# Down tiles kept whole in fp32 and multiplied in two 64-column halves of the array

**Trace summary.** How to read it: one execution, slowest core, us unless ns; L and a number is a source line. 1 busy time by engine, 2 the same in 40 slices (tenths; PEclk the granted TensorE clock), 3 DMA queues, 4 the chain that set the end, 5 groups by cost and what they waited for, 6 DMA issues and landing times.

```text
span 404.7 us, 4845 instructions; the slowest of 8 cores (397.9 to 404.7 us)
## 1 busy us (share of the span) xinstructions
PE 372.9 (92%) x1712; PEld 259.3 (64%) x1712; DVE 331.3 (82%) x470; ACT 267.2 (66%) x334; POOL 69.8 (17%) x89
## 2 busy tenths in 40 slices
PE   7999999999999999999999999599899988787674
PEld 5988687868788887576686776255555645444341
DVE  0675886979896328988889879989999999999992
ACT  2475635597858157877779596627689978772933
POOL 1010030411323004005041032000000232422240
PEclk9999999999999999999999999969999999999989
DMA  7994494506161205383695685967999999999101
GB/s 216 329 254 185 179 305 144 209 11 245 69 259 42 104 15 208 104 296 121 211 307 186 221 298 217 336 203 223 320 338 356 343 344 345 307 300 300 70 2 26
DMA packets 13220, 86.48 MB, mean 214 GB/s; under 512 B 1459, under 2 KB 2115, under 8 KB 3212
## 3 DMA queue, kind: packets, MB, share of 16 engines
q1 hardware_dynamic: 12566, 85.64, 63.4%
q10 hardware_dynamic: 630, 0.53, 0.5%
HBM read 85.37 MB, written 0.26 MB: 212 GB/s over the span
## 4 chain that ended last, share of the span: by engine, by line
DVE 47%; PE 41%; issue 5%; ACT 4%; DVEq 0%; ACTq 0%; POOL 0%; POOLq 0%
DVE w_lo L902 26%; PE bank L1354 6%; PE bank L1349 5%; PE bank L1350 5%; PE bank L1424 5%; PE bank L1428 5%; PE bank L1425 5%; DVE u_c L1267 4%; PE bank L1332 3%; DVE xc L1035 2%; ACT w_hi L567 2%; DVE u_c L1258 1%; DVE l L1059 1%; PE bank L1477 1%; DVE yf L1278 1%
## 5 line engine op out<-in xcount | busy, mean ns | idle before, releaser
L902 DVE TENSOR_TENSOR w_lo<-w_raw,w_hi 128x2048 fp32r<-128x2048 f32 x77 | 174.1, 2283 | 12.2 <-ACT w_hi L567 12.2
L567 ACT ACTIVATE w_hi<-w_raw 128x2048 fp32r<-128x2048 f32 x74 | 139.5, 1908 | 2.2 <-PE bank L1354 2.1
L1349 PE MATMUL bank<-w_hi,h_hi 128*66 128x512 f32 (+1 forms) x144 | 57.8, 402 | 0.0
L1350 PE MATMUL bank<-w_hi,h_lo 128*66 128x512 f32 (+1 forms) x144 | 56.6, 393 | 0.0
L1424 PE MATMUL bank<-h_hi,w_hi 128*128 128x512 f32 x128 | 51.4, 402 | 0.0
L1425 PE MATMUL bank<-h_lo,w_hi 128*128 128x512 f32 x128 | 50.4, 393 | 0.0
L548 POOL TENSOR_TENSOR u_y<-u_c 128x128 f32<-128x128 f32 x11 | 23.8, 2163 | 115.9 <-ACT u_c L841 115.9
L1354 PE MATMUL bank<-w_lo,h_hi 128*66 128x512 f32 (+1 forms) x144 | 39.4, 395 | 1.0 <-DVE w_lo L902 0.9
L525 POOL TENSOR_TENSOR k_t<-k_t,f_t 128x445 f32<-128x445 f32 x8 | 8.3, 1038 | 168.1 <-DVE f_t L1015 168.1
L1349 PE MATMUL bank<-w_hi,g_hi 128*66 128x512 f32 x88 | 34.8, 396 | 0.3 <-issue 0.3
L1350 PE MATMUL bank<-w_hi,g_lo 128*66 128x512 f32 x88 | 34.6, 394 | 0.0
(11 more groups left out here) (195 smaller groups left out, 591.7 us busy)
## 6 DMA issues: line engine op xcount, KB each, us to landing
w_raw<-weights_dram SPq DMA_DIRECT2D x77, 1024.0 KB, 7.0
x_in<-x_dram SPq DMA_DIRECT2D x4, 512.0 KB, 11.7
lru_w<-lru_w_dram SPq DMA_DIRECT2D x1, 1024.0 KB, 18.5
v_own<-v_tm ACTq DMA_DIRECT2D x2, 132.0 KB
x<-x_dram SPq DMA_DIRECT2D x1, 264.0 KB
g_post<-gains_dram SPq DMA_DIRECT2D x1, 264.0 KB
g_pref<-gains_dram SPq DMA_DIRECT2D x1, 264.0 KB
g_postf<-gains_dram SPq DMA_DIRECT2D x1, 264.0 KB
```

Of the source, the lines that this page charges most:

```text
L567: A(w_hi[PART_SLOT[n]][:, :], w_raw[RAW_SLOT[n]][:, :], ACT.Copy).then_inc(hi_ready, 1)
L902: V.tensor_tensor(w_lo[PART_SLOT[n]][:, :], w_raw[RAW_SLOT[n]][:, :], w_hi[PART_SLOT[n]][:, :].bitcast(F32), ALU.subtract).then_inc(lo_rea ...
L1349: MM(psum, xh, part_of(w_hi, n, k), start=first, stop=False)
L1350: return MM(psum, xl, part_of(w_hi, n, k), start=False, stop=False)
```

**Starting point.**

| | before |
|---|---|
| time, median of 3 runs | 406.89 us (406.84 to 407.3) |
| profiled execution: time, span of the slowest core | 406.42 us, 404.7 us |
| spans of the eight cores | 397.9 to 404.7 us |
| busy: PE, DVE, ACT, POOL | 92%, 82%, 66%, 17% |
| split, low part (VectorE) | 77 tiles, 2283 ns each |
| split, high part (ScalarE) | 74 tiles, 1908 ns each |
| HBM read | 85.37 MB |

**Reference program.**

```python
h2 = rmsnorm(x, norm_pre_ffn[l])
up = causal_dwconv(h2 @ w_up[l], conv_f_w[l], conv_f_b[l])      # 1024 -> 2 x 2816
u_gate, u_val = jnp.split(up, 2, axis=-1)
y = jax.nn.gelu(u_gate, approximate=True) * u_val
x = x + rmsnorm(y @ w_down[l], norm_post_ffn[l])                 # 2816 -> 1024
```

**Patch.** The down tiles are no longer split: TensorE takes `w_raw` in fp32, with y in fp32 as the stationary operand of 64 columns. The left half of the output columns goes to rows 0 to 63 of bank 0, the right half to rows 64 to 127. A raw buffer that held a down tile is filled again when the tile's product is done. Gating moves from GpSimd to VectorE, and the parts of y are no longer made. The row norm works on 128 x 512 at once; a product with `fold` adds the sums of squares of the two halves. The last input, gain and output are laid out in the same way.

```diff
-        yf = ffn("yf", [P, KF, 2 * OWN], F32R)
+        yf = ffn("yf", [P, KF, OWN])
...
                 m = before(RAW_SLOT, n)
-                if m >= 0:
+                if m >= TILE["down0"]:
+                    sp.wait_ge(tile_done, m + 1)
+                elif m >= 0:
                     sp.wait_ge(lo_ready, m + 1)
...
-                if g:
+                if 0 < g < N_UPG - 2:
                     split_hi(n + 4)
...
-                if g < N_UPG - 1:
+                if g < N_UPG - 2:
                     split_hi(n + 5)
...
-            for b in range(2):
-
-                act.wait_ge(*((down_summed, 1) if b == 0 else (tile_done, TILE[f"down{N_UPG - 2}"] + 1)))
-                A(sums[:, HALF * b:HALF * b + HALF], bank[b][:, :], ACT.Copy).then_inc(sums_read, 1)
             nc.scalar.preload_act_table_set(SET_EXP)
-            rms_halves(OWN, lambda b: bank[2 + b][0:OWN, :], lambda b: (down_done, b + 1), 0,
-                       d_squared, d_half, d_ln, d_rs)
+            act.wait_ge(down_done, 1)
+            A(junk_t[:, 0:HALF], bank[0][:, :], ACT.Square, accum_out=col(ssq, 0)).then_inc(d_squared, 1)
+            act.wait_ge(d_summed, 1)
+            A(col(rs_c, 0), bank[2][:, 0:1], ACT.Ln, bias=col(eps_col, 0), scale=1.0 / D).then_inc(d_ln, 1)
+            act.wait_ge(d_ln, 1)
+            A(col(rs_c, 0), col(rs_c, 0), ACT.Exp, scale=-0.5).then_inc(d_rs, 1)
...
+            def gated(g):
+
+                uc = u_c[g % 2]
+                dve.wait_ge(gelu_done, g + 1)
+                dve.wait_ge(tap0, 4 * g + 4)
+                V.tensor_tensor(yf[:, 2 * g:2 * g + 2, :], uc[:, 0:2, :], uc[:, 2:4, :], ALU.mult).then_inc(y_made, 1)
...
             for g in range(N_UPG):
                 n = TILE[f"up{g}a"]
-                split_lo(n + 4)
-                if 0 < g < N_UPG - 1:
+                if g < N_UPG - 2:
+                    split_lo(n + 4)
+                if g:
                     taps(g - 1)
-                split_lo(n + 5)
-                if 2 <= g < N_UPG - 1:
-                    gated_parts(g - 2)
...
+                if g < N_UPG - 2:
+                    split_lo(n + 5)
+                if g >= 2:
+                    gated(g - 2)
             taps(N_UPG - 1)
...
+            gated(N_UPG - 2)
+            gated(N_UPG - 1)
+            dve.wait_ge(g_postf_landed, 2 * 16)
+            dve.wait_ge(d_squared, 1)
+            V.tensor_tensor(o_g[:, 0:HALF], bank[0][:, :], g_postf[:, :], ALU.mult).then_inc(d_gained, 1)
...
+            V.scalar_tensor_tensor(out=x1_own[:, :], in0=o_g[:, 0:HALF], scalar=col(rs_c, 0), in1=x1_own[:, :],
+                                   op0=ALU.mult, op1=ALU.add).then_inc(x2_ready, 1)
...
+            def down(g):
+
+                n = TILE[f"down{g}"]
+                slot = RAW_SLOT[n]
+                pe.wait_ge(w_landed[slot], 16 * RAW_SLOT[:n + 1].count(slot))
+                pe.wait_ge(y_made, g + 1)
+                for k in range(2):
+                    kb = 2 * g + k
+                    for b in range(2):
+                        for t in range(OWN // COLS):
+                            row = OWN * b + COLS * t
+                            ins = MM(bank[0][row:row + COLS, :], yf[:, kb, COLS * t:COLS * t + COLS],
+                                     w_raw[slot][:, HALF * (2 * b + k):HALF * (2 * b + k) + HALF],
+                                     start=kb == 0, stop=kb == KF - 1)
...
             for g in range(N_UPG):
...
-                if g == 2:
+                down(g)
+                if g == 1:
                     up_turn(N_UPG - 1)
+            pe.wait_ge(fold_made, 2)
+            pe.wait_ge(d_squared, 1)
+            MM(bank[2][:, 0:1], fold[:, :], col(ssq, 0), start=True, stop=True).then_inc(d_summed, 1)
```

More of the change, by code:

```diff
@@ L39 @@
 LAST = PRE - (NT - 1) * P
+COLS = 64
 HALF = D // 2
@@ L150, in layer @@
         amask = new("amask", [P, M])
-        fold = new("fold", [P, OWN])
+        fold = new("fold", [P, P])
         off_sig_b = top[0]
@@ L164, in layer @@
         g_lo = ffn("g_lo", [P, KD, M], F32R)
-        yf = ffn("yf", [P, KF, 2 * OWN], F32R)
+        yf = ffn("yf", [P, KF, OWN])
         u_tm = [ffn(f"u_tm{s}", [P, HALF]) for s in range(2)]
         u_c = [ffn(f"u_c{s}", [P, 4, OWN]) for s in range(2)]
-        u_y = [ffn(f"u_y{s}", [P, 2, OWN]) for s in range(2)]
         w_raw.append(ffn(f"w_raw{R_FFN}", [P, WT]))
@@ L180, in layer @@
         g_pref = res("g_pref", [P, D])
-        g_postf = res("g_postf", [P, D])
-        x1_own = at("x1_own", [P, D], F32, off_v + 2 * size([P, D]))
+        g_postf = res("g_postf", [P, HALF])
+        x1_own = at("x1_own", [P, HALF], F32, off_v + 2 * size([P, D]))
         off_vo = top[0]
@@ L249, in layer @@
         junk_t = late("junk_t", [P, D])
-        sums = at("sums", [P, D], F32, off_own + size([P, D]))
         assert tail_end[0] <= top[0]
@@ L377, in layer @@
         y_made = sem("y_made")
-        yf_hi_ready = sem("yf_hi_ready")
-        yf_ready = sem("yf_ready")
         x1_moved = sem("x1_moved")
         fold_made = sem("fold_made")
-        down_summed = sem("down_summed")
-        sums_read = sem("sums_read")
         down_done = sem("down_done")
         d_squared = sem("d_squared")
-        d_half = sem("d_half")
+        d_summed = sem("d_summed")
         d_ln = sem("d_ln")
@@ L479, in _ @@
                     sp.wait_ge(kv_done, HEADS)
-                    sp.dma_start(g_postf[0:M, :], gains[G_POSTF:G_POSTF + 1, :].to_broadcast([M, D]))\
-                        .then_inc(g_postf_landed, 16)
+                    for b in range(2):
+                        sp.dma_start(g_postf[OWN * b:OWN * b + OWN, :],
+                                     gains[G_POSTF:G_POSTF + 1, HALF * b:HALF * b + HALF].to_broadcast([OWN, HALF]))\
+                            .then_inc(g_postf_landed, 16)
                 tile(n)
+            sp.wait_ge(x2_ready, 1)
             for b in range(2):
-                sp.wait_ge(x2_ready, b + 1)
-                cols = slice(HALF * b, HALF * b + HALF)
-                sp.dma_start(out[:, cols], x1_own[0:OWN, cols]).then_inc(stored, 16)
+                sp.dma_start(out[:, HALF * b:HALF * b + HALF], x1_own[OWN * b:OWN * b + OWN, :]).then_inc(stored, 16)
             sp.wait_ge(stored, 2 * 16)
@@ L539, in _ @@
             i_times_x(HEADS - 1)
[L541 to L551, removed]
         @block.scalar
@@ L841, in gelu @@
                 A(u_c[g % 2][:, 0:2, :], u_c[g % 2][:, 0:2, :], ACT.Gelu_apprx_tanh).then_inc(gelu_done, 1)
-            act.dma_start(x1_own[0:OWN, :], x1[HALO:M, :]).then_inc(x1_moved, 16)
+            for b in range(2):
+                act.dma_start(x1_own[OWN * b:OWN * b + OWN, :], x1[HALO:M, HALF * b:HALF * b + HALF])\
+                    .then_inc(x1_moved, 16)
             def first_tap(g):
@@ L863, in _ @@
                     nc.scalar.preload_act_table(ACT.Gelu_apprx_tanh)
-                if g == N_UPG - 1:
-                    split_hi(n + 5)
                 act.wait_ge(tile_done, TILE[f"up{g}b"] + 1)
@@ L876, in _ @@
                     gelu(g - 2)
-            split_hi(TILE["down4"])
+            first_tap(N_UPG - 1)
             gelu(N_UPG - 2)
[L879 to L884, removed]
             gelu(N_UPG - 1)
-            split_hi(TILE["down10"])
-            for b in range(2):
-                act.wait_ge(*((down_summed, 1) if b == 0 else (tile_done, TILE[f"down{N_UPG - 2}"] + 1)))
-                A(sums[:, HALF * b:HALF * b + HALF], bank[b][:, :], ACT.Copy).then_inc(sums_read, 1)
             nc.scalar.preload_act_table_set(SET_EXP)
-            rms_halves(OWN, lambda b: bank[2 + b][0:OWN, :], lambda b: (down_done, b + 1), 0,
-                       d_squared, d_half, d_ln, d_rs)
+            act.wait_ge(down_done, 1)
[4 more added lines that the diff above has]
+            A(col(rs_c, 0), col(rs_c, 0), ACT.Exp, scale=-0.5).then_inc(d_rs, 1)
         @block.vector
@@ L977, in _ @@
             dve.wait_ge(consts_made, ALL_CONSTS)
-            V.tensor_tensor(fold[:, :], ident[:, 0:OWN], ident[:, OWN:2 * OWN], ALU.add).then_inc(fold_made, 1)
+            for b in range(2):
+                V.tensor_tensor(fold[:, OWN * b:OWN * b + OWN], ident[:, 0:OWN], ident[:, OWN:2 * OWN], ALU.add)\
+                    .then_inc(fold_made, 1)
             dve.wait_ge(g_spread, 1)
@@ L1205, in _ @@
             split_lo(TILE["out1b"])
[L1207 to L1221, removed]
             split_lo(TILE["up0a"])
@@ L1246, in _ @@
             split_lo(TILE["up1a"])
-            gained(M, 0, out_squared, g_post, out_gained)
             for b in range(2):
-                add_to(x1, M, b, out_gained, out_rs, x1_ready)
+                cols = slice(HALF * b, HALF * b + HALF)
+                V.tensor_tensor(o_g[0:M, cols], bank[b][0:M, :], g_post[0:M, cols], ALU.mult).then_inc(out_gained, 1)
+            for b in range(2):
+                cols = slice(HALF * b, HALF * b + HALF)
+                dve.wait_ge(out_gained, b + 1)
```

(38 more changed lines are left out.)

**Predicted.** VectorE was taken to bound up to about 361 us, then TensorE's or the DMA's pace: first down product 360.5, eleven tiles 21.5, last turn 0.5, tail 5.5, span 388, time 390.2 us, range 386.5 to 403.

**Outcome.** Change in run time: -4.8%.

| | before | after |
|---|---|---|
| time, median | 406.97 us | 387.73 us (387.03 to 388.14) |
| ratio | | 0.9524 (0.9508 to 0.9541) |
| profiled execution: time, span | 406.42 us, 404.7 us | 388.14 us, 386.4 us |
| spans of the eight cores | 397.9 to 404.7 us | 380.6 to 386.4 us |
| last down product ends | 399.2 us | 380.5 us |

The kernel is 19.2 us faster; 386.5 to 403 us had been forecast, with 390.2 as the likeliest. In the experiments a kernel is compared by its ratio with the kernel before in the same job, over the undisturbed executions of both, since two jobs differ a little; 1% is 4.1 us.

A forecast was written before the change was run, and what follows sets the result against it.

The forecast's parts named there:

- the open step: Down stage: the two column halves work at once in the array, 1.95 us a tile instead of 3.9.
- The stage's length: Down stage on TensorE: eleven tiles of overlapped fp32 products take 21.5 us, so products end at 382.5 us.
- The start of the stage: TensorE's first down product moves from 362.0 to about 360.5 us, as the last up split ends at 359.
- The lighter gating: Gating on VectorE costs about 0.3 us a group against 0.15 + 0.43; seven groups bring the last up split forward 2 us.
- The tail: From the last down product to the end of the span: left at the old kernel's 5.5 us despite the one-piece norm.
- Time outside the span: Part of the kernel's time beyond its span, taken as 2.2 us: span 388, time 390.2 us.
- the last turn: End of the down products, behind the 21.5 us of eleven overlapped tiles: put at 0.5 us.
- the weights would not bind: Down stage: the 4.7 MB of weights still to come after 361 us take 14.5 us and land by 375.
- The other side: Down stage: halves run one behind the other, 43 us, products end at 404, kernel 411.5 us; chance of slower 0.20.

**Why the prediction was right, and which terms of it were off.**

**The main cause.** The down stage had two limits, and the change takes both away. Before, VectorE's splits of the down tiles held the chain up to 391.2 us, and 8 us of TensorE's products, among them the sum of the two row halves, came behind that. After, the last split ends at 359.4 us, and the down stage is 19.2 us of TensorE's fp32 products without a wait, because the left and right half of the output columns are computed at the same time in two halves of the array: 0.218 us an instruction. With the splits gone but both halves in the same 64 columns of the array, an instruction took 0.433 us, the stage 38.1 us, and the kernel 1.0008 (0.9967 to 1.0049) of the time before: no gain. With the overlap but the splits kept, it took 0.9831 (0.9789 to 0.9874): 1.7% of the 4.8%. Neither part alone brings the gain; together they bring 0.9524.

**That the halves overlap** was the open step, and it held in full: two weight loads start together every 0.43 us, where with both halves in the same columns one does. The Trainium skill, "TensorEngine Tiling (Array Packing)", Key Properties, says that tiles of the array run their loads and products in parallel; the 19.2 against 38.1 us agree.

**The stage's length** was forecast as 21.5 us and measured as 19.2. This is the term that was mis-sized. The 0.48 us between the two instructions of one fp32 product was taken from a single pair at the end of the kernel; in a long row of such instructions without overlap it is 0.433, and 0.218 with it. That is 1.9 us of the 2.3; the other 0.4 is rounding, as four products of two such instructions are 3.84 us and were put at 3.9. The stage is most of the 2.5 us by which 390.2 was too long.

**The start of the stage** was forecast at 360.5 us and came at 360.9. The lighter gating had been put at 0.3 us a group instead of 0.58, seven times, so 2 us in all. It was 0.20 us on the chain instead of 0.6, and came up six times: from the first split of the up stage to the last it is 55.1 us instead of 57.3. But this stretch began 0.9 us later on the slowest core (304.4 against 303.5 us), so the last up split ended at 359.4 and not at 358.6.

**The tail** was put at 5.5 us and took 5.9. The norm is not where the 0.4 us came from. It has a new product between the square and the logarithm (0.14 + 0.37 us), and still from the end of the products to the end of the last addition it is 2.6 us, against 2.75 before (399.21 to 401.96). The stores are: the first of the two went out under the second half's addition, and now both wait for the one addition, so that the second starts some 0.6 us behind it. The last addition (L1220, L1268) and the two stores (SPq), timelines of the kernel before and after:

```profile
400.56 1.40 DVE L1220 SCALAR_TENSOR_TENSOR x_own<-o_g,rs_c,x_own 64x512 f32<-64x512 f32 x2
401.33 1.18 SPq L486 DMA_DIRECT2D out_dram<-x_own  x2
...
382.30 0.75 DVE L1268 SCALAR_TENSOR_TENSOR x_own<-o_g,rs_c,x_own 128x512 f32<-128x512 f32 x1 [0.33 <-ACT rs_c L872]
383.08 1.14 SPq L484 DMA_DIRECT2D out_dram<-x_own  x2
```

**Time outside the span** was taken as 2.2 us, and was 1.7 in the profiled execution. The sum is thus: stage -2.3, the last turn -0.1 (0.40 us instead of 0.5), start +0.4, tail +0.4, which is -1.6: a span forecast as 388 and measured as 386.4. The rest of the 2.5 us is the 0.5 of time outside the span and the 0.4 by which the median lies below the profiled execution.

**That the weights would not bind** was right: they had been put at 375 us and were in at about 373.7, 5 us before the last tile began. The margin is small, though. With half of the down products left out the kernel was only at 0.9455 (0.9405 to 0.9505), and TensorE waited for three of the last tiles, the last of which came at 376.5 us.

**The other side**, 411.5 us with the halves one behind the other, was the right rival, and it was overpriced by the same 0.48 us: its stage was put at 43 us and took 38.1, and such a kernel took 408.57 us beside 407.74 before.

**What to carry to other kernels.**

Where one engine prepares data for another and both are close to full, taking the preparation away only moves the limit; ask at once what the consumer needs for the unprepared data, and whether half of its array is idle. An fp32 stationary operand of 64 columns leaves room for a second product beside it: give it the other half of the output rows, and four fp32 products cost what two did (1.75 us a tile, against 3.46 with both halves in the same columns). Look too at where small work of the last group stands in the queue of the busy engine: with the splits of the down tiles kept, one gating behind ten of them held TensorE for 6.8 us. And where a chain of waits leaves an engine, look whether that was the engine's last work of the kind: the chain of the kernel before leaves VectorE at 391.2 us, but the last split runs from 392.0 to 394.3, beside the products.

**What the runs showed of the hardware.**

- The overlap of the two halves doesn't need alternating instructions. Left, left, right, right ran 16 instructions in 3.63 us at full clock, against 3.58 for left, right, left, right; an engine that starts its instructions strictly in order and overlaps only neighbours would need 5.2, an estimate from the 0.433 us of an instruction without overlap, six slots for every eight instructions.
- The granted clock fell to 0.81 for some 10 us while TensorE was busy throughout, in the kernel with left, left, right, right, and it cost that kernel's stage 2 us. 0.81 is between the two levels, 1.2 and 2.4 GHz, and on the slowest core it is the mean granted in each stretch of 3 us there. All eight cores of that execution had it for a time. In the kernel with the splits kept, cores 0, 1, 4 and 5 had it, and cores 2, 3, 6 and 7 multiplied at 1.00 from 370 us up to their wait for the last gating. With the halves in the same 64 columns all eight cores stayed at 1.00 for 30 us of busy TensorE and more, the slowest for 39, and so did all eight of the changed kernel through their down stage. The Trainium skill, "TensorE: Matmul & The Clock Gate", Part 1, describes beside the low and the full state a peak-current limit that takes a whole die to 13/16 of the full clock, which is 0.81. The value agrees with the 0.81 here. That a whole die goes down together does not hold in the kernel with the splits kept, where two cores of either die did; what brings the clock to 0.81 no run here shows.
- A short wait near the end costs twice. After 6.8 us of waiting TensorE was at 0.50, 1.2 GHz, and its last tile took 3.70 us instead of 1.75; with products added to fill the wait it took 2.48 us, at 0.91 on the mean from 387 to 391 us. With half of the down products left out, waits of 0.8, 1.8 and 2.2 us with 1.1 us of products between them came before a last tile at 0.50 as well.
